# A hybrid DeltaNet / RG-LRU layer on one core: six PSUM banks for the correction products, and another order of VectorE's work around the recurrence

**Trace summary.** How to read it: one execution, slowest core, us unless ns; L and a number is a source line. 1 busy time by engine, 2 the same in 40 slices (tenths; PEclk the granted TensorE clock), 3 DMA queues, 4 the chain that set the end, 5 groups by cost and what they waited for, 6 DMA issues and landing times. The chain is left out here.

```text
span 1682.3 us, 24800 instructions
## 1 busy us (share of the span) xinstructions
PE 1605.9 (95%) x9814; PEld 1494.2 (89%) x9814; DVE 1033.5 (61%) x1745; ACT 772.6 (46%) x1621; POOL 347.9 (21%) x272
## 2 busy tenths in 40 slices
PE   7879999999999999999996999999999999999997
PEld 2679999998999999899966899999999999999886
DVE  1658879698787969788754635643563651253434
ACT  4335563655656464555622653565366630221211
POOL 1122322121222211123210212212221121143110
PEclk9899999999999999999998999999999999999999
DMA  9110212012121201112230221211211253244123
GB/s 333 34 60 26 70 29 93 20 40 70 56 70 30 93 20 54 59 53 70 66 103 21 72 73 52 72 58 55 70 59 60 80 165 107 82 156 143 52 76 125
DMA packets 115854, 127.25 MB, mean 76 GB/s; under 512 B 6461, under 2 KB 97430, under 8 KB 115738
## 3 DMA queue, kind: packets, MB, share of 16 engines
q1 hardware_dynamic: 115594, 125.60, 23.3%
q10 hardware_dynamic: 144, 0.07, 0.0%
HBM read 105.56 MB, written 20.09 MB: 75 GB/s over the span
## 5 line engine op out<-in xcount | busy, mean ns | idle before, releaser
L106 PE MATMUL mb<-h_hi,s_w_hi 128*128 128x384 f32 x1104 | 373.2, 338 | 2.4 <-POOL s_w_lo L1620 1.6
L108 PE MATMUL mb<-h_hi,s_w_lo 128*128 128x384 f32 x1104 | 370.6, 336 | 0.0
L107 PE MATMUL mb<-h_lo,s_w_hi 128*128 128x384 f32 x1104 | 370.6, 336 | 0.0
L106 PE MATMUL db<-h_hi,d_w_hi 128*128 128x384 f32 x792 | 279.7, 353 | 6.6 <-ACT padded_rows L507 3.5
L108 PE MATMUL db<-h_hi,d_w_lo 128*128 128x384 f32 x792 | 268.2, 339 | 0.0
L107 PE MATMUL db<-h_lo,d_w_hi 128*128 128x384 f32 x792 | 268.1, 339 | 0.0
L1620 POOL TENSOR_TENSOR s_w_lo<-s_w,s_w_hi 128x1024 fp32r<-128x1024 f32 x48 | 128.0, 2670 | 498.6 <-ACT s_w_hi L1645 498.6
L106 PEld LDWEIGHTS mb<-h_hi,s_w_hi 128*128 128x128 f32 x1104 | 207.2, 188 | 4.4 <-POOL s_w_lo L1620 2.2
L107 PEld LDWEIGHTS mb<-h_lo,s_w_hi 128*128 128x128 f32 x1104 | 207.2, 188 | 1.1
L108 PEld LDWEIGHTS mb<-h_hi,s_w_lo 128*128 128x128 f32 x1104 | 207.2, 188 | 0.0
L106 PEld LDWEIGHTS db<-h_hi,d_w_hi 128*128 128x128 f32 x792 | 150.3, 190 | 7.5 <-ACT padded_rows L507 3.8
(11 more groups left out here) (292 smaller groups left out, 2877.6 us busy)
## 6 DMA issues: line engine op xcount, KB each, us to landing
d_w<-in_w_in SPq DMA_DIRECT2D x34, 512.0 KB, 4.7
d_dt<-decay_rows SPq DMA_DIRECT2D x16, 576.0 KB, 5.3
d_qg<-decay_rows SPq DMA_DIRECT2D x16, 512.0 KB, 7.6
s_w<-in_w_gate SPq DMA_DIRECT2D x16, 512.0 KB, 4.1
s_w<-in_w_in SPq DMA_DIRECT2D x14, 512.0 KB, 4.0
branch_a<-d_kq SPq DMA_DIRECT2D x8, 576.0 KB, 3.3
branch_b<-l_z SPq DMA_DIRECT2D x8, 576.0 KB, 2.8
merge_gates_b<-l_gates SPq DMA_DIRECT2D x8, 576.0 KB, 5.5
```

The costliest lines, as they stand in the source:

```text
L106: pe.matmul(out, hi, rhi, start=(k == 0), stop=False)
L107: pe.matmul(out, hi, rlo, start=False, stop=False)
L108: return pe.matmul(out, lo, rhi, start=False, stop=(last and stop))
```

**Starting point.**

| what | value |
|---|---|
| time, median of 3 runs (lowest to highest) | 1684.13 us (1681.06 to 1686.14) |
| the profiled execution: its time, its span | 1684.13 us, 1682.3 us |
| TensorE busy | 1605.9 us (95% of the span) |
| VectorE busy | 1033.5 us (61%) |
| ScalarE busy | 772.6 us (46%) |
| GpSimd busy | 347.9 us (21%) |
| mean granted clock of TensorE | 0.984 |
| DMA of the decays into `d_qg`, issue to landing, 16 DMAs | median 7.6 us |

**Reference program.**

```python
def gdn_branch(qkv, z, gate_cols, p, s_f, s_b):
    qkv = jax.nn.silu(dwconv_centred(qkv, p['conv_a_w'], p['conv_a_b']))   # 4 taps
    q, k, v = split(qkv);  q, k = l2norm(q), l2norm(k)
    ...
    o_f, sf_new = delta_rule_chunked(q, k, v, g_f, bet_f, s_f)
    o_b, sb_new = delta_rule_chunked(flip(q), flip(k), flip(v), flip(g_b), flip(bet_b), s_b)
    o = rmsnorm(o_f + flip(o_b), p['onorm_a_w'])
    return o * jax.nn.silu(z), sf_new, sb_new

def delta_rule_chunked(q, k, v, g, beta, s0):
    ...
    sol = lax.linalg.triangular_solve(lower, rhs, left_side=True, lower=True, unit_diagonal=True)
    def step(s, xs):
        w_c, u_c, qg_c, qk_c, kd_c, dl_c = xs
        v_new = u_c - jnp.einsum('bhck,bhkv->bhcv', w_c, s)
        o_c = jnp.einsum('bhck,bhkv->bhcv', qg_c, s) + jnp.einsum('bhcj,bhjv->bhcv', qk_c, v_new)
        s = s * dl_c[..., None, None] + jnp.einsum('bhck,bhcv->bhkv', kd_c, v_new)
        return s, o_c
```

**Change tried.**

- The correction products `mt` use six banks (0, 1, 3, 2, 4, 5) in place of three twice; their wait for ScalarE's copy of three products earlier goes away. As banks 2, 4 and 5 hold the products of keys and queries, the wait on `kqt` moves from ahead of `back(1, 0)` to ahead of the fourth group of `mt`. The first level of `back` goes from banks 4 and 5 to 0 and 1.
- VectorE's order between the solve and step 0 was: three taps of the keys, three taps of the values, the gate of the keys, both scalings of the queries. It becomes: three taps of the keys, both scalings of the queries, three taps of the values; the gate of the keys goes into step 0.
- The three remaining taps of the queries go from steps 1, 3 and 4 to steps 3, 4 and 5.
- The filler per step, the same 13 units in all, goes from (1, 2, 2, 2, 2, 1, 2, 1, 0) to (1, 2, 0, 2, 2, 2, 2, 2, 0), in all heads but the last.

```diff
--- before.py
+++ after.py
@@ -274,10 +274,10 @@
             return s if (s == 0 or d == 0) else NT - s
 
         def back_bank(level, d, p):
-            return bank[4 + d if level == 1 else (2 + 2 * d + p if level == 2 else 2 * d + p)]
+            return bank[d if level == 1 else (2 + 2 * d + p if level == 2 else 2 * d + p)]
 
         def mt_bank(n):
-            return bank[(0, 1, 3)[n % NG]]
+            return bank[(0, 1, 3, 2, 4, 5)[n]]
 
         @block.sync
         def _(sp):
@@ -984,8 +984,7 @@
                         project(block_of(h, 3), 0, range(0 if last else 4, 6))
                         pe.wait_ge(S["w1p"], (h + 1) * 2)
                         pe.wait_ge(S["w1d"], (h + 1) * 2)
-                    if n >= NG:
-                        pe.wait_ge(S["mt_out"], h * 2 * NG + n - NG + 1)
+                        pe.wait_ge(S["kqt"], (h + 1) * NG * DIRS)
                     for t in range(TG * g, TG * (g + 1)):
                         mm = pe.matmul(mt_bank(n)[:, t % TG * 3 * B:(t % TG + 1) * 3 * B], umat[:, d * NT + t, :],
                                        einv(d, t)[:, rc[d]], start=True, stop=True)
@@ -1004,7 +1003,6 @@
 
                 project(block_of(h, 3), 0, range(6, KT))
                 pe.wait_ge(S["mt_out"], h * 2 * NG + NG)
-                pe.wait_ge(S["kqt"], (h + 1) * NG * DIRS)
                 back(1, 0)
                 pe.wait_ge(S["mt_out"], h * 2 * NG + 2 * NG)
                 pe.wait_ge(S["w2c"], h * 4 + 4)
@@ -1022,7 +1020,7 @@
                 back(3, 1)
 
                 units = [(g, k) for g in range(1, NG) for k in range(KT)][3:]
-                per_step = (1, 2, 2, 2, 2, 1, 2, 1, 0) if not last else (1, 2, 1, 2, 1, 2, 1, 2, 1)
+                per_step = (1, 2, 0, 2, 2, 2, 2, 2, 0) if not last else (1, 2, 1, 2, 1, 2, 1, 2, 1)
 
                 def fill(s):
                     first = sum(per_step[:s])
@@ -1344,10 +1342,10 @@
 
                 if not last:
                     conv(h + 1, 0, range(1, TAPS))
-                    conv(h + 1, 1, range(1, TAPS))
-                    silu(h + 1, 0)
                 for d in range(DIRS):
                     scaled_queries(d)
+                if not last:
+                    conv(h + 1, 1, range(1, TAPS))
 
                 for s in range(STEPS):
                     if s:
@@ -1374,10 +1372,12 @@
                                                          in1=bank[2 + 2 * d][:, P:2 * P], op0=ALU.mult, op1=ALU.add
                                                          ).then_inc(S["st"], 1)
                     if not last:
-                        if s == 2:
+                        if s == 0:
+                            silu(h + 1, 0)
+                        elif s == 2:
                             silu(h + 1, 1)
-                        elif s in (1, 3, 4):
-                            conv(h + 1, 2, ((1, 3, 4).index(s) + 1,))
+                        elif s in (3, 4, 5):
+                            conv(h + 1, 2, (s - 2,))
                         elif s == 6:
                             silu(h + 1, 2)
             norms(H - 1)
```

**After the run.** The edit cost 1.4% of the run time.

The changed kernel takes 1705.66 us (median of 4 runs, 1703.47 to 1709.05) against 1685.14 us (4 runs, 1681.06 to 1686.19) for the kernel before: ratio 1.0138, 95% interval 1.0116 to 1.0161, so slower by about 23 us. The two medians are 20.5 us apart; all 21 executions of the changed kernel on record lie between 1701.72 and 1715.55 us, with a median of 1708.21 us. The profiled execution spans 1707.7 us. One execution of the first experiment's kernel took 4103.31 us and stands outside that experiment's ratio. The direction was forecast, the size was not: about 12.5 us were.

A forecast was written before the change was run, and what follows sets the result against it. TensorE was taken to bound the front stage. Seven heads, each 2.5 us lost at step 0's start less 0.7 us won by the filler, gave about +12.5 us on 1684.1: 1697 us, 8 in 10 between 1688 and 1707.

The forecast's parts named there:

- The wait for the decays: Between key taps and query scaling: VectorE would idle some 5 us until the decays land near 485 us.
- The start of step 0: Scaling of the queries ahead of the value taps: step 0's first result starts some 2.5 us later a head.
- the gate of the next keys: Moved into step 0: about 2.3 us long, said to fit VectorE's idle 1.5 us or so there.
- The wait of TensorE for the masked products: At the fourth `mt` group: 1.7 us of new wait a head, disappearing inside step 0's later start.
- The side case of the prediction: Decays land early, so only the wait for the masked products remains: +7 us, 1691 us; no separate chance given.
- The filler: In the recurrence: takes away half of TensorE's wait for new values, 0.7 us a head, 5 us in seven heads.

The follow-up runs named there:

- the first experiment: The changed kernel with the banks of the correction products and the place of the wait for the masked products put back; ratio 1.0217 to the kernel before.

**Why the prediction had the direction right and the size wrong.**

The main cause of the measured outcome is that VectorE, by its new order, needs the decays of the queries 5.3 to 6.7 us before their DMA lands. It waited 40.7 us for them in the seven heads whose order was changed, and the value taps, now behind that wait, ended 1.8 us or more after the old start of step 0. The loss was removed, with VectorE's order kept, by letting the DMA queue issue these decays ahead of the next head's: the time fell from 1.0138 to 1.0049 of the kernel before, and with the PSUM banks and their waits put back too, to 0.9984. The rest, 1.0049, is the second cause, TensorE's wait for the masked products ahead of its fourth group of correction products.

Point by point:

- The wait for the decays was read rightly from the trace of before: issue behind the masked products, 7.6 us to landing, key taps done 5 us too early.
- The start of step 0 was put at 2.5 us later a head, 17.5 us in all. In seven heads it came 19.5 us later, 2.8 a head. Three undisturbed heads moved by 2.3 to 2.4 us. The first two moved by 1.7 and 2.1 us, as they had waited for TensorE before. In the fourth, at a low granted clock, it was 3.15 us, and in the sixth, where the decays landed about 1 us later, 5.6 us: GpSimd's subtraction (the low halves of the next weights) began just ahead of the last value tap and stretched the three taps from 4.33 to 6.31 us. That the sum came out near is in part luck.
- The step that failed: the gate of the next keys was said to fit into the 1.5 us that VectorE stands idle in step 0, at no cost. By the forecast's own figure the gate took about 2.3 us, so 0.8 us did not fit and were put at nothing without a reason. That 2.35 us was itself a stretched length, beside GpSimd's selection of decays; when VectorE was ready in time (with the scaling put back behind the value taps, and with the decays issued first) the gate took 1.35 us and step 0 2.13 us, against 2.09 before, so it does fit. In the changed kernel VectorE was late, and in five heads the gate began behind the start of GpSimd's subtraction: it took 3.00 us, and step 0 3.44 us. This term was put at nothing and step 0 measured 7.5 us more over seven heads, 6.7 us of it in those five; 0.8 us came from the sixth head's low clock. Part of it comes back: steps 1 to 8 then took 24.27 us, against 24.85 where the gate took 1.35 us, so the gate's net cost is some 0.7 us a head. The Trainium skill, "SBUF — State Buffer", section "SBUF: two separate sides", says that a VectorE operation with two SBUF inputs and a GpSimd operation that reads SBUF contend for a shared pair of SBUF ports, which goes to the one that starts first, for the whole of it, while the other is blocked. The trace agrees in both directions: with GpSimd 0.66 us ahead the gate took 3.00 us and GpSimd 2.44; with the gate 0.06 us ahead it took 1.35 and GpSimd 3.54.
- The wait of TensorE for the masked products was put at 1.7 us a head (measured: six waits of 1.5 to 1.7 us and one of 0.9 in the last head, 10.3 us in all; none in the first head) and said to disappear inside the later start of step 0. It did: removing it alone gave nothing back. What was missed is that removing it makes the kernel slower, 1.0217. With that stop, GpSimd's subtraction comes 1.75 us later (it waits for ScalarE's copy), behind the start of the last value tap in six heads of seven, and TensorE's idle time is split; without it TensorE stood 33.0 us in seven waits of up to 5.7 us, and its granted clock fell to 0.50. So the two new waits are not terms to be added: with VectorE's old order the bank change costs 0.75% (1.0055 with the scaling alone put back, 0.998 with banks and scaling put back), and with the new order it saves 0.8% (1.0138 for the whole change, 1.0217 with the banks alone put back).
- The side case of the prediction, decays in time and the wait for the masked products alone, was put at 1691 us; with the decays issued first the ratio was 1.0049 and with the scaling put back 1.0055, which on 1684.13 us is 1692 to 1693 us.
- The filler was put at 0.7 us a head, as half of TensorE's wait for the new values. With the banks and the scaling put back, that wait fell from 11.4 to 5.1 us, and what is left of the change (filler, gate in step 0, later query taps) won 0.6 us a head in steps 1 to 8 and 0.2% in all (0.998). Which of the three won it was not tried one by one.
- The clock was left out of the sum. In the sixth head the granted clock stood at 0.50, its lower level of 1.2 GHz, at the end of a wait of 3.76 us and behind it, and step 0's products took 1.06 us in place of 0.61.

The parts of the profiled difference add up to 19.5 + 7.5 - 6.0 = 21.0 us, against 17.5 + 0 - 5 forecast; the largest part of the miss is the 7.5 us of step 0. The rest of the profiled difference lies mainly in the last head and in the stage behind the heads, whose length differs by some 4 us between profiled executions of kernels that are the same there (774.7 to 779.0 us from the last head's last new-value row to the end).

**What to carry to other kernels.**

Before work on an engine is put in another order, look up for each moved operation when its inputs land, not only when they were used: an input that never showed a wait may have been hidden by the very work that is moved behind it. If the order is wanted, move the issue of the DMA too. Where two new waits run side by side, price them by undoing both, one, and the other; here TensorE's wait table named the one that it meets first (10.3 us), and undoing only that one made the kernel worse. And before work is moved into an engine's idle time, compare its length with that time, and look at what runs beside it there: the gate took 1.35 us alone, 2.35 and 3.00 us beside GpSimd's work.

**What the runs showed of the hardware.**

- Two DMAs of 512 KB each landed a median of 7.7 us after issue when two of 576 KB stood ahead of them in the queue, and 4.6 us when they went first; the two of 576 KB then went from 5.6 to 7.1 us.
- A VectorE operation of 1.35 us took 3.00 us when it started 0.66 us after GpSimd's subtraction (2.44 us); when it started 0.06 us ahead it took 1.35 us, and the subtraction 3.54. The one that started first kept about its length, and the other gave the time.
- TensorE stood from 697.77 to 701.53 us in the sixth head of the changed kernel. The granted clock was 0.50 from 700 to 704 us, 0.70 from 704 to 708 and 1.00 from there.
- Short stops do not by themselves explain the other falls. In the fourth head of the changed kernel the clock was down (0.57 from 484 to 488 us) soon after a stop of 1.58 us, but behind the five other stops of 1.5 to 1.7 us at that place the group took its usual 2.22 us; and in the second head of the kernel before it was 0.63 from 284 to 288 us, although TensorE was busy throughout from 280 to 288 us. What brought it down there is not shown.
